# Attention tiles of 8 rows by 16 columns, transposes in row halves, and a last latent tile of 64 tokens

### Which function is being tuned?

```python
D_MODEL, SEQ, GRID_W, CTX_LEN = 1024, 4096, 64, 256
NA_HEADS, NA_HEAD_DIM, WIN_R, WIN_C = 8, 64, 8, 16
h = rms_norm(x, norm_g) * (1.0 + scale) + shift
z = h @ w_in
a_u, a_v, a_g, b_q, b_k, b_v, b_g = jnp.split(z, SPLIT_POINTS, axis=-1)
q, k = rms_norm(b_q, q_norm_g), rms_norm(b_k, k_norm_g)   # per head
...
def neighborhood_attention(q, k, v, k_ctx, v_ctx, rpb):
    # each query: its clamped window of 8 grid rows x 16 columns, and all 256 context keys
    s_lat = einsum(q, k_window) * scale + bias[rpb]; s_lat = where(in_win, s_lat, NEG_INF)
    s_ctx = einsum(q, k_ctx) * scale
    m = max(s_lat, s_ctx); p_lat, p_ctx = exp(s_lat - m), exp(s_ctx - m)
    return (p_lat @ v_window + p_ctx @ v_ctx) / (sum(p_lat) + sum(p_ctx))
out_b = neighborhood_attention(...) * silu(b_g)
new_x = x + gate * (concat([out_a, out_b]) @ w_out)
```

### What does the change do?

A query tile becomes 8 rows by 16 columns. It sees all 15 row slots that are needed and 24, 32, 32 or 24 columns of keys, so 360, 480, 480 or 360 latent keys in 3 or 4 chunks, beside the two chunks of context. The probabilities of queries 0 to 63 and of queries 64 to 127 are transposed by separate instructions into two PSUM banks; ScalarE copies one bank, VectorE the other. With 15 slots the last latent tile (number 7) has 64 tokens. Its high parts and low parts stand side by side as 128 columns of one stationary operand, which is multiplied by the high and by the low part of the weights; the lower 64 rows of the result are copied over by ScalarE and added by VectorE. The values are stored once, by whole rows, and three bias tables are made instead of four.

```diff
-SLOTS = 2 * ROWS
-LT = SLOTS * GW // P
+SLOTS = ROWS + 8 - 1
+LT = -(-SLOTS * GW // P)
+HT = LT - 1
-GR, HC = 4, 32
-KR, KC = GR + WR - 1, HC + WC // 2
-LAT = KR * KC
-CR = 3
+HC = P // ROWS
+NG = GW // HC
+START = [min(max(HC * g - WC // 2, 0), GW) for g in range(NG)]
+KC = [min(HC * (g + 1) + WC // 2, GW) - START[g] for g in range(NG)]
+LAT = [SLOTS * c for c in KC]
+CR = [P // c for c in KC]
+QH = P // 2
...
     def h_parts(t, half):
         ks = slice(4 * half, 4 * half + 4)
+        if t == HT:
+            return s_hi[t % 2][:, ks, 0:GW], s_hi[t % 2][:, ks, GW:P]
...
             def store_v(t):
-                for half in range(2):
-                    for r in range(2):
-                        at = r * GW + half * TPAD
-                        sp.dma_start(v_d[half, SLOT_OF[t] + r], v_sb[t % 2][at:at + KC, :]).then_inc(v_out[t % 2], 16)
+                rows = v_d[SLOT_OF[t]:SLOT_OF[t] + width(t) // GW].rearrange("r c d -> (r c) d")
+                sp.dma_start(rows, v_sb[t % 2][0:width(t), :]).then_inc(v_out[t % 2], 16)
...
             def mask_bias(t):
-                nc.gpsimd.tensor_tensor(bias[b][:, 0:LAT], mask[g % 2][:], bias[b][:, 0:LAT],
-                                        ALU.subtract).then_inc(bias_ready, 1)
+                latent = biases(t)[:, 0:LAT[g]]
+                nc.gpsimd.tensor_tensor(latent, mask[g % 2][:, 0:LAT[g]], latent, ALU.subtract).then_inc(bias_ready, 1)
...
             def tile_product(t, bank, weights, k):
+                if t == HT:
+                    both = s_hi[t % 2][:, k, :]
+                    nc.tensor.matmul(banks[:, bank], both, weights[:, k, 0, :], start=(k == 0), stop=False)
+                    return nc.tensor.matmul(banks[:, bank], both, weights[:, k, 1, :], start=False, stop=(k == KT - 1))
...
             def turn_probs(t):
-                for j, (first, n) in enumerate(CHUNKS):
-                    at = B_PT * DA + j * P
-                    last = nc.tensor.transpose(bank_pairs[0:n, at:at + P], scores[t % SRING][:, first:first + n], ident[:])
+                for j, (first, n) in enumerate(CHUNKS[t // H]):
+                    for part in range(2):
+                        rows = slice(part * QH, (part + 1) * QH)
+                        last = nc.tensor.transpose(banks[0:n, B_PT + part, j * QH:(j + 1) * QH],
+                                                   scores[t % SRING][rows, first:first + n], ident[rows, rows])
...
             def copy_probs(t):        # ScalarE
-                nc.scalar.activation(p_T[t % PRING][0:rows, 0:LC, :],
-                                     banks[0:rows, B_PT].rearrange("p (j c) -> p j c", j=LC), ACT.Copy
+                nc.scalar.activation(p_T[t % PRING][:, 0:n, 0:QH],
+                                     banks[:, B_PT, 0:n * QH].rearrange("p (j c) -> p j c", j=n), ACT.Copy
...
             def copy_probs(t):        # VectorE
-                nc.vector.tensor_copy(p_T[t % PRING][:, LC:, :],
-                                      banks[:, B_PT + 1, 0:CTX].rearrange("p (j c) -> p j c", j=2)
+                nc.vector.tensor_copy(p_T[t % PRING][:, 0:n, QH:P],
+                                      banks[:, B_PT + 1, 0:n * QH].rearrange("p (j c) -> p j c", j=n)
...
             def split_queries(t):     # VectorE, two rows of each tile
-                    for b in range(2):
+                    for b in range(NG):
...
+            def take_low_half(bank, i):     # ScalarE, i = 0 keys, 1 values
+                act.wait_ge((k_done, v_done)[i], HT + 1)
+                nc.scalar.activation(low_half[0:GW, i * DA:(i + 1) * DA], banks[GW:P, bank], ACT.Copy).then_inc(lows_taken, 1)
+            def add_low_half_of_keys():     # VectorE
+                dve.wait_ge(lows_taken, 1)
+                keys = banks[0:GW, k_bank(HT)]
+                nc.vector.tensor_tensor(keys, keys, low_half[0:GW, 0:DA], ALU.add).then_inc(lows_added, 1)
+            def add_low_half_of_values():   # VectorE
+                dve.wait_ge(lows_taken, 2)
+                dve.wait_ge(v_out[HT % 2], 16 * (HT // 2))
+                nc.vector.tensor_tensor(v_sb[HT % 2][0:GW], banks[0:GW, v_bank(HT)], low_half[0:GW, DA:2 * DA], ALU.add
+                                        ).then_inc(v_copied, 1)
```

More of the change, by code:

```diff
@@ L32 @@
 RPR, RPC = 2 * WR - 1, 2 * WC - 1
-SLOTS = 2 * ROWS
-LT = SLOTS * GW // P
+SLOTS = ROWS + 8 - 1
+LT = -(-SLOTS * GW // P)
+HT = LT - 1
 TILES = LT + CTX // P
-GR, HC = 4, 32
-NG = OWN // P
-KR, KC = GR + WR - 1, HC + WC // 2
-LAT = KR * KC
-KEYS = LAT + CTX
-CR = 3
[L42 to L45, removed]
+HC = P // ROWS
[4 more added lines that the diff above has]
+CR = [P // c for c in KC]
+LC = [-(-SLOTS // r) for r in CR]
+CHUNKS = [[(r * KC[g], min(CR[g], SLOTS - r) * KC[g]) for r in range(0, SLOTS, CR[g])]
+          + [(LAT[g], P), (LAT[g] + P, P)] for g in range(NG)]
+MLAT, MLC, MCH = max(LAT), max(LC), max(len(c) for c in CHUNKS)
+KEYS = MLAT + CTX
+TR = SLOTS + ROWS - 1
+TOP = TR - RPR - (WR // 2 - 1)
+TPAD = WC // 2
 TW = RPC + 2 * TPAD + 1
+TABLES = (0, 1, 1, 2)
 ITEMS = NG * H
@@ L86, with width @@
 POOL_SPLITS = (*range(NKV + 2 * KT, NKV + 3 * KT), *range(NIN + HALF, NIN + KT))
+def width(t):
+    return GW if t == HT else P
 def k_bank(t):
@@ L122, in build_program @@
     sgu_d = inp("sgu_norm_g", [1, DA])
-    rpb_d = inp("rpb_rows", [NG // 2, H * TR * TW])
-    mask_d = inp("mask", [NG, P, LAT])
+    rpb_d = inp("rpb_rows", [1, H * TR * TW])
+    mask_d = inp("mask", [NG, P, MLAT])
     y_d = nc.dram_tensor("y", [D, OWN], F32, kind="ExternalOutput").ap()
-    v_d = nc.dram_tensor("v_rows", [2, SLOTS, KC, DA], F32, kind="Internal").ap()
-    table_d = nc.dram_tensor("bias_tables", [NG, HC, H * TR, KC], F32, kind="Internal").ap()
+    v_d = nc.dram_tensor("v_rows", [SLOTS, GW, DA], F32, kind="Internal").ap()
+    table_d = [nc.dram_tensor(f"bias_table{i}", [HC, H * TR, KC[TABLES.index(i)]], F32, kind="Internal").ap()
+               for i in range(3)]
     es = ExitStack()
@@ L159, in build_program @@
     least, den, rden_col = sb("least", [P, SRING]), sb("den", [P, 2, H]), sb("rden_col", [P, H])
-    bias, mask = [sb(f"bias{i}", [P, KEYS]) for i in range(BRING)], [sb(f"mask{i}", [P, LAT]) for i in range(2)]
+    bias, mask = [sb(f"bias{i}", [P, KEYS]) for i in range(BRING)], [sb(f"mask{i}", [P, MLAT]) for i in range(2)]
     w_a = sb("w_a", [P, KT, 2, DA], F32R)
@@ L171, in build_program @@
         [("q", [P, 2, H // 2, NG, P], F32R)] + [(f"scores{i}", [P, KEYS], F32) for i in range(2, SRING)]
-        + [(f"p_T{i}", [P, len(CHUNKS), P], F32) for i in range(2)],
+        + [(f"p_T{i}", [P, MCH, P], F32) for i in range(2)],
         [("x_res", [P, KT, OWN], F32)] + [(f"result{i}", [P, OWN], F32) for i in range(4)])
@@ L191, in build_program @@
         + [(f"branch{c}", [P, OWN], F32) for c in range(GROUPS)],
-        [(f"v_win{i}", [P, DA], F32) for i in range(LC)]
-        + [(f"v_win{LC + i}", [P, DA], F32) for i in range(LC)]
+        [(f"v_win{i}", [P, DA], F32) for i in range(2 * MLC)]
         + [("stream_pad", [P, GROUPS * OWN], F32), ("rden", [P, DA], F32)])
@@ L218, in build_program @@
     table_out = sem("table_out")
-    vwin_in = [[sem(f"v_win_in{i}_{j}") for j in range(LC)] for i in range(2)]
+    vwin_in = [[sem(f"v_win_in{i}_{j}") for j in range(MLC)] for i in range(2)]
     bias_in = [sem(f"bias_in{i}") for i in range(BRING)]
@@ L283, in split_count, with vwin_loads @@
         return w_split, n + 1 - sum(other < n for other in POOL_SPLITS)
+    def vwin_loads(g, j):
+        return 16 * sum(j < LC[other] for other in range(g % 2, g + 1, 2))
     def group_of(j):
@@ L314, in key_places, with x_column, biases @@
         at = SLOT_OF[t] * GW if t < LT else SLOTS * GW + (t - LT) * P
-        hi, lo = (k_T[:, part, :, at:at + P] for part in range(2))
-        return banks[:, turn_bank(t)].rearrange("p (h c) -> p h c", h=H // 2), hi, lo
+        hi, lo = (k_T[:, part, :, at:at + width(t)] for part in range(2))
+        return banks[:, turn_bank(t)].rearrange("p (h c) -> p h c", h=H // 2)[:, :, 0:width(t)], hi, lo
     def query_piece(t, row):
-        groups, at = slice(t // 2 * 2, t // 2 * 2 + 2), slice(2 * (t % 2) + row, P, GR)
-        src = banks[:, TOK_BANKS[t]].rearrange("p (h r b c) -> p h r b c", h=H // 2, r=2, b=2)[:, :, row]
-        return src, *(q[:, part, :, groups, at] for part in range(2))
+        at = slice(2 * t + row, P, ROWS)
+        src = banks[:, TOK_BANKS[t]].rearrange("p (h r b c) -> p h r b c", h=H // 2, r=2, b=NG)[:, :, row]
+        return src, *(q[:, part, :, :, at] for part in range(2))
     def group_tokens(ap, g):
-        rg, half = divmod(g, 2)
-        rows = ap[:, :, rg * GR * GW:(rg + 1) * GR * GW].rearrange("p a (r c) -> p a r c", c=GW)
-        return rows[:, :, :, half * HC:(half + 1) * HC]
+        return ap.rearrange("p a (r c) -> p a r c", c=GW)[:, :, :, g * HC:(g + 1) * HC]
     def by_group(bank):
```

(87 more changed lines are left out.)

111 lines of the change are left out of this document (65 added, 46 removed).

### What did one profiled run look like?

The page is one execution under the profiler, slowest core; times in us unless marked ns, Lnnn a source line. Parts: engine busy times, 40 slices in busy tenths (PEclk is TensorE's granted clock), DMA queues, the critical chain, the costliest instruction groups (busy, mean ns, idle before and its releaser), DMA issues.

```text
span 381.8 us, 6071 instructions; the slowest of 8 cores (379.9 to 381.8 us)
## 1 busy us (share of the span) xinstructions
PE 370.9 (97%) x2242; PEld 304.0 (80%) x2242; DVE 203.8 (53%) x457; ACT 171.1 (45%) x357; POOL 95.0 (25%) x90
## 2 busy tenths in 40 slices
PE   7699999999999999999999999999999999999996
PEld 8486668888888888888888888878787888788885
DVE  1465456783756613589423885543566676413422
ACT  3343335571554422536434812454697776602200
POOL 2100001341222101053450530007369846000000
PEclk9789999999999999999999999999999999999999
DMA  7998874357877644873729237314466773603022
GB/s 194 303 338 273 256 218 161 100 144 176 198 144 152 143 120 139 246 220 94 239 72 306 95 112 204 111 49 124 136 190 193 211 225 96 219 5 111 27 95 99
DMA packets 40642, 62.41 MB, mean 163 GB/s; under 512 B 17604, under 2 KB 22212, under 8 KB 39588
## 3 DMA queue, kind: packets, MB, share of 16 engines
q1 hardware_dynamic: 40612, 62.02, 56.5%
HBM read 57.29 MB, written 7.01 MB: 168 GB/s over the span
## 4 chain that ended last, share of the span: by engine, by line
PE 81%; issue 9%; POOL 5%; DMA 3%; SPq 1%; DVE 0%; ACT 0%; POOLq 0%
PE banks L305 21%; PE banks L307 21%; PE banks L306 21%; PE banks L828 4%; PE banks L806 4%; DMA mod_blocks<-w_mod 3%; POOL bias L553 3%; PE banks L793 2%; PE banks L644 2%; PE banks L604 2%; POOL act_lo L572 1%; PE banks L770 1%; PE banks L657 1%; PE banks L622 1%; POOL w_a L536 1%
## 5 line engine op out<-in xcount | busy, mean ns | idle before, releaser
L305 PE MATMUL banks<-act_hi,w_a 128*128 128x512 f32 x160 | 63.4, 396 | 0.0
L307 PE MATMUL banks<-act_hi,w_a 128*128 128x512 f32 x160 | 62.4, 390 | 0.0
L306 PE MATMUL banks<-act_lo,w_a 128*128 128x512 f32 x160 | 62.3, 390 | 0.0
L1175 DVE TENSOR_TENSOR w_a<-w_raw,w_a 128x512 fp32r<-128x512 f32 x52 | 35.1, 704 | 41.6 <-ACT w_a L916 41.6
L916 ACT ACTIVATE w_a<-w_raw 128x512 fp32r<-128x512 f32 x64 | 38.2, 628 | 39.6 <-DMA w_raw<-weights 26.5
L553 POOL TENSOR_TENSOR bias<-mask,bias 128x440 f32<-128x440 f32 x32 | 36.0, 1136 | 16.7 <-DMA bias<-bias_tables 16.7
L305 PE MATMUL banks<-w_a,act_hi 128*128 128x512 f32 x96 | 38.4, 400 | 0.0
L307 PE MATMUL banks<-w_a,act_lo 128*128 128x512 f32 x96 | 37.4, 390 | 0.0
L306 PE MATMUL banks<-w_a,act_hi 128*128 128x512 f32 x96 | 37.4, 390 | 0.0
L519 POOL TENSOR_TENSOR h_rstd<-h_meansq,minus_half 128x8 f32<-128x8 f32 x14 | 23.9, 1710 | 53.0 <-DVE h_meansq L1217 53.0
L1458 DVE CUSTOM_DVE_ANT_0 scores<-banks,bias 128x696 f32<-128x696 f32 x32 | 28.0, 879 | 17.0 <-PE banks L793 12.7
(11 more groups left out here) (125 smaller groups left out, 681.0 us busy)
## 6 DMA issues: line engine op xcount, KB each, us to landing
w_raw<-weights SPq DMA_DIRECT2D x72, 256.0 KB, 4.7
mod_blocks<-w_mod SPq DMA_DIRECT2D x8, 1024.0 KB, 9.7
bias<-bias_tables SPq DMA_DIRECT2D x32, 220.0 KB, 3.9
w_gate<-w_gate SPq DMA_DIRECT2D x8, 512.0 KB, 5.6
x_t<-x_rows SPq DMA_DIRECT2D x6, 512.0 KB, 6.2
x_cols<-x_columns SPq DMA_DIRECT2D x6, 512.0 KB, 7.9
v_win<-v_rows SPq DMA_DIRECT2D x12, 240.0 KB, 4.9
v_rows<-v_sb SPq DMA_DIRECT2D x32, 80.0 KB
```

The costliest lines, as they stand in the source:

```text
L305: nc.tensor.matmul(bank, left[0], right[0], start=first, stop=False)
L306: nc.tensor.matmul(bank, left[0], right[1], start=False, stop=False)
L307: return nc.tensor.matmul(bank, left[1], right[0], start=False, stop=last)
L1175: nc.vector.tensor_tensor(w[:, 1, :], raw[n % RAW][:], w[:, 0, :].bitcast(F32), ALU.subtract).then_inc(w_split, 1)
```

### How long did it take before?

| | |
|---|---|
| time, median of 3 runs | 384.01 us (383.43 to 384.26) |
| profiled execution, its own time | 383.57 us |
| its span, slowest core (core 4) | 381.8 us |
| TensorE busy | 370.9 us, 97%, 2242 matmuls |
| TensorE weight loads busy | 304.0 us, 80% |
| VectorE / ScalarE / GpSimd busy | 203.8 / 171.1 / 95.0 us |
| granted TensorE clock, core 4 | 0.991 of full speed |
| DMA | 62.41 MB in 40642 packets |

### What happened to the run time?

New time over old: 1.0202, so slower.

The changed kernel took 392.1 us (median of 4, 390.73 to 392.8) against 383.88 us of the kernel before: ratio 1.0202, 95% interval 1.0177 to 1.0228. It is 2.0% slower, where 376.4 us was forecast.

What follows compares the result with a forecast made beforehand. TensorE's own work was taken as the bound, as long as no other engine steps in. The terms 3.0 + 2.4 + 3.2 - 1.0 = 7.6 us off 384.0 gave 376.4 us, range 370.5 to 383.5 us.

Steps and rivals of the forecast that it cites:

- TensorE sets the pace wherever the change acts: Whole changed region: TensorE, busy 97% of the span, bounds the time, so shortening its work shortens the kernel.
- The last latent tile, two products instead of three: Keys and values of the last latent tile: 16 matmuls fewer, 3.7 us saved, 0.7 us given back for a longer chain.
- Value products: Attention, two of four query tiles: 20 matmuls instead of 24, 0.24 us for each of eight head pairs, 2.0 us.
- 0.4 us for the scores: Attention scores: mean width falls from 696 to 676 columns, worth 0.4 us at most.
- Half transposes: Attention probabilities, transposed in row halves whose loads partly overlap: 0.70 us an item, 0.10 saved 32 times, 3.2 us.
- The rival, one load after another: Attention transposes limited by single loads: 1.3 us an item, 16 us more, about 395 us; slower had chance 0.13.
- GpSimd: 1.24 us for 480 columns, 1 us lost: Mask subtraction in the middle two query tiles: about 1.24 us at 480 columns, may return 1 us around items 10 to 17.
- the terms of attention: Attention's part of the sum: 2.4 us from value products and scores, 3.2 from transposes, less 1.0 for masking on GpSimd.

### Why was the prediction wrong?

The prediction took TensorE's own work as the measure, forecast 7.6 us less, and named half transposes held up by their weight loads as the way to a slower kernel. The time went up by 8.2 us, and those transposes were not the reason.

**The step that failed.** The prediction opens with "TensorE sets the pace wherever the change acts ... as long as no other engine steps in", and the only thing it then asks beside TensorE is how long GpSimd masks the bias. It never asked how the bias gets there: GpSimd already waited 16.7 us for bias loads in the kernel before, and the changed kernel cuts its value loads in a way that delays them.

**The main cause: the transfers of the values were not in the sum at all.** The change stores the values once, by whole grid rows, and cuts each window out of them when it loads it. That pattern has 3, 4 or 5 rows as its slowest dimension, and the loads then keep only that many of the 16 DMA engines busy: with 4 rows, four packets in flight, a busy share of 0.2 and about 90 GB/s. The bias loads of the following items are issued behind them and landed after 9.2 us instead of 3.9. GpSimd waited 30.2 us for them instead of 16.7, VectorE could not clear the score banks, and TensorE stood still for 15.2 us at the scores (0.7 us before). This was shown from both sides: the kernel before with nothing but a padded source, so that its loads had 3 rows as slowest dimension, went from 383.3 to 401.08 us (ratio 1.0466), and the changed kernel with contiguous windows took 378.72 us against 392.1. With the stores of the change and one load per grid row, which reads the same addresses, it took 382.34 us. In the prediction the new storing and loading of the values has no term at all.

**The last latent tile, two products instead of three: 3.7 us less 0.7 us.** Right, and little of the 0.7 us was needed. From the transposes of keys at 106.94 us (108.18 us in the changed kernel) to those at 172.22 us (169.99 us) there are 65.3 us before and 61.8 us after, 3.5 us saved. Only 2.3 us of it shows at the entry of attention on the slowest cores, because the changed kernel's was already 1.2 us later at the first of the two points; the cores of the kernel before differ by 1.8 us among themselves there (105.48 to 107.31 us).

**Value products: 0.24 us for each of eight pairs, and 0.4 us for the scores.** Right for the values: 20 products advance the chain by 1.25 us, 24 by 1.46. So for the scores: with half transposes behind them in each case, twelve products take 0.95 us at 360 columns, 1.05 to 1.08 us at 440 (the kernel before with the halves alone) and 1.10 to 1.13 us at 480. Over eight pairs of each of the two new widths that is an estimate of 0.5 us saved.

**Half transposes: from 0.80 to about 0.70 us an item, 3.2 us in all.** The direction was right and the size was not: twelve take 0.45 us and ten 0.39 us up to the next step, so the sequence of TensorE is shorter by 0.35 us or more an item where 0.10 us was forecast. The rival, one load after another at 1.3 us an item, did not come about. The Trainium skill, "TensorE: Matmul & The Clock Gate", section "Part 3: Packing small matmuls — row/col tiling", says that a weight load overlaps with products in flight only when the row groups differ, and these numbers agree. But a shorter sequence is not a shorter kernel: with the halves alone TensorE was busy for 7.6 us less (363.3 against 370.9 us) and the kernel was only 0.4% faster (382.13 us). The trace of that run shows a wait of 0.53 to 0.73 us at most pairs for VectorE. Its two additions of the bias, with the copy (0.13 us longer than before) and an operation of 0.68 us on an earlier tile's output between them, became the loop that sets a pair's time at 4.07 us. With contiguous windows the pairs of 480 columns took 4.23 us, as those of 440 did before, and only those of 360 columns gained, at 3.72 us. That this loop is the next limit is read from the traces; it was not tried apart.

**GpSimd: 1.24 us for 480 columns, 1 us lost.** The duration was right (1.19 to 1.26 us). The waiting was not in the masking but in what it waited for; whether the masking itself cost 1 us was not measured.

With the cause removed the kernel took 378.7 us, inside the forecast range of 370.5 to 383.5 us but not because the terms added up. It is 4.5 us under the kernel before (383.26 us), where 7.6 us was forecast. The stage of keys and values gave about its 3.0 us (2.9 us at the entry of attention on the slowest cores); from there to the last value products 1.7 us were gained (101.0 to 99.3 us), where the terms of attention came to 2.4 + 3.2 - 1.0 = 4.6 us. That TensorE sets the pace was therefore wrong a second time, inside attention, with VectorE in its place.

The lost clock is a consequence. After TensorE had waited 3 to 4.4 us, the twelve score products took 2.21 us instead of 1.29 at a granted clock of 0.50 (1.2 GHz); the same is seen in the kernel before with strided value loads (2.11 us after a wait of 3.1 us, clock 0.50). So each long wait costs more than its length: the same products kept TensorE busy for 363.5 us in the changed kernel and for 358.2 us with contiguous windows.

### What carries over to other kernels?

Read a changed DMA by its slowest dimension on both sides and not only by its bytes: 256 KB cut out of four strided rows moved at about 90 GB/s here, with four packets in flight, while contiguous loads of the same size together with the bias kept 15 to 20 in flight at 252 GB/s. The loss is then not where that transfer is used, since TensorE had no wait for a value window in the trace, but at whatever is issued behind it in the same queue. And before a saving on the busiest engine is counted in full, follow one period around all engines: the halves took 7.6 us off TensorE's busy time and 1.2 us off the kernel.

### What did the runs show of the hardware?

- A load of few strided blocks has few packets in flight: four at 4 rows (91 GB/s), three at 3 rows (71 and 72 GB/s), two at 2 rows (50 GB/s), of 2048 bytes and some 85 ns each. Parts of the bias loads issued behind it wait: they land after 9.2 us instead of 3.9.
- Transposes of 64 rows in two halves of the array: 12 of 64 columns in 0.45 us against 6 of 128 columns in 0.80 us, though the number of weight loads doubles.
- Twelve score products, half of them on 256 context columns, take 0.95 us when the latent ones have 360 columns, 1.05 to 1.08 at 440 and 1.10 to 1.13 at 480, with half transposes behind them; with full transposes behind them it was 1.16 us at 440.
- After waits of 3 to 4.4 us, and in the run with contiguous windows after one of 2.35 us, TensorE resumed at 1.2 GHz (granted clock 0.50 from 288.4 to 294.0 us): 2.21 us for products that take 1.29 us at 2.4 GHz. After waits of 1.06 us and 1.67 us the duration was 1.29 us.
